# A decoder layer on eight cores: earlier bias additions, a later output step, bank-by-bank block ends, a kept pool block and paired second-norm statistics

## What was changed

Five edits. The bias additions of the attention scores (DVE) are emitted right behind the score matmuls, and only the exponentials (ACT) stay between the fillers. The second norm's last step for a block of channels (ACT and the store) is emitted one step later, at the head of the next block's step. `f1_block` runs the last two of its eight contraction steps bank by bank. The pool projection of the first half keeps its last 128 tokens in `uh_t`, and the second half reads them there in place of projecting them again. The second norm's sums use 64 output columns each, values in the lower and squares in the upper 64 partitions of one bank; steps are queued and issued three at a time from seven buffers, and the moments are spread to both partition halves by further ACT operations. The closing 256-token parts keep the old form of the sums.

```diff
...
+        uh_t = k.sb("uh_t", [P, 4, 256], BF16)
...
+        r_uh = [Reg() for _ in range(4)]
...
                             psum[sbk[e_]][:, j * 256:j * 256 + ws[j]], kT, qT, start=True, stop=True))
                 k.group(fns, reads=qkr, writes=[ps_reg[sbk[0]], ps_reg[sbk[1]]])
-                def soft(e_):
+                def soft(e_, exps):
                     h = g * 4 + 2 * hp + e_
...
                     preg = pt_regs(sidx)
                     segs = [(0, 2, ws[0])] if ws[0] == ws[1] else [(0, 1, ws[0]), (1, 1, ws[1])]
-                    for (j0, nj, w) in segs:
+                    for (j0, nj, w) in (() if exps else segs):
                         tmp = aT4.A(ti * 512 + j0 * 256, [[256, nj], [1, w]])
...
                         k.op(DVE, lambda tmp=tmp, src=src, bsrc=bsrc: nc.vector.tensor_tensor(tmp, src, bsrc, ALU.add),
                              reads=[ps_reg[sbk[e_]], r_const], writes=treg)
-                    for (j0, nj, w) in segs:
+                    for (j0, nj, w) in (segs if exps else ()):
                         tmp = aT4.A(ti * 512 + j0 * 256, [[256, nj], [1, w]])
                         pt = pt_ap(sidx, j0 * 256, [[256, nj], [1, w]])
                         k.op(ACT, lambda pt=pt, tmp=tmp: nc.scalar.activation(pt, tmp, AF.Exp), reads=treg, writes=preg)
-                return [lambda: soft(0), lambda: soft(1)]
+                soft(0, False)
+                soft(1, False)
+                return [lambda: soft(0, True), lambda: soft(1, True)]
 
...
             ui = pg_ % 2
             st = {}
-            taus = list(range(1 if hf == 0 else 0, 9))
+            taus = list(range(1, 9))
             grps = [taus[i:i + 2] for i in range(0, len(taus), 2)]
...
                     copy_evac(k.evac_eng(), u_t[:, ui, grp[0]:grp[0] + len(grp), :],
                               psum[bk][:, 0:256 * len(grp)].rearrange("p (a c) -> p a c", c=256), None, [ps_reg[bk]], [aU[ui]])
+                    if hf == 0 and gi == len(grps) - 1:
+                        k.op(ACT, lambda: nc.scalar.copy(uh_t[:, pg_, :], u_t[:, ui, 8, :]), reads=[aU[ui]], writes=[r_uh[pg_]])
                     if gi == len(grps) - 1:
...
 
                         def mm(c0, n, tau, band, first, final):
+                            src = uh_t[:, pg_, cc * 128:(cc + 1) * 128] if tau == 0 else u_t[:, ui, tau, cc * 128:(cc + 1) * 128]
                             fns.append(lambda: nc.tensor.matmul(
-                                psum[bk][:, c0:c0 + n], u_t[:, ui, tau, cc * 128:(cc + 1) * 128], bands_t[:, pg_ * 3 + band, 0:n],
+                                psum[bk][:, c0:c0 + n], src, bands_t[:, pg_ * 3 + band, 0:n],
                                 start=first, stop=final))
...
                             if not opening:
                                 mm(s_ * 128, 16, tau - 1, 1, False, True)
-                        k.group(fns, reads=[aU[ui], r_bands], writes=[ps_reg[bk]])
+                        k.group(fns, reads=[aU[ui], r_uh[pg_], r_bands], writes=[ps_reg[bk]])
                         regs = aT2.R(pc * 1024 + tq * 512, 512)
...
             ps_held[bq] = False
 
+        t12b = t12_t[:].bitcast(BF16)
+        pfeed = {"n": 0, "q": []}
+
+        def pair_buf(i, j):
+            return ybs_t[:, 2 * i + j, :] if i < 3 else t12b[:, i - 3, 512 * j:512 * j + 512]
+
+        def pair_regs(i):
+            return r_ybs[2 * i:2 * i + 2] if i < 3 else [r_t12[i - 3]]
+
+        def pair_feed(key, m, c0):
+            yoff = m * 1024 + c0
+            yreg = aT1.R(yoff, 512)
+            ysrc = aT1.A(yoff, [[1, 512]])
+            i0 = pfeed["n"] % 7
+            pfeed["n"] += 1
+            k.op(ACT, lambda: nc.scalar.copy(pair_buf(i0, 0), ysrc), reads=yreg, writes=pair_regs(i0))
+            k.op(ACT, lambda: nc.scalar.activation(pair_buf(i0, 1), ysrc, AF.Square), reads=yreg, writes=pair_regs(i0))
+            pfeed["q"].append((key, m, i0))
+            if len(pfeed["q"]) > 4:
+                pair_pe(3)
+
+        def pair_pe(n):
+            fns, rds, wrs = [], [r_ones], []
+            for _ in range(n):
+                key, m, i0 = pfeed["q"].pop(0)
+                if m == 0:
+                    stat[key] = new_bank(hold=True)
+                bk = stat[key]
+                for j in range(2):
+                    fns.append(lambda bk=bk, j=j, m=m, i0=i0: nc.tensor.matmul(
+                        psum[bk][64 * j:64 * j + 64, :], onesm[:, 0:64], pair_buf(i0, j), start=(m == 0), stop=(m == KC - 1)))
+                rds += pair_regs(i0)
+                wrs.append(ps_reg[bk])
+            k.group(fns, reads=rds, writes=wrs)
+
+        def pair_flush():
+            if pfeed["q"]:
+                pair_pe(len(pfeed["q"]))
+
+        def pair_moments(key, si):
+            bk = stat[key]
+            s1 = 2 + 2 * si
+            mean = psum[bk][0:64, :]
+            k.op(ACT, lambda: nc.scalar.activation(st_t[64:128, 0, :], mean, AF.Square), reads=[ps_reg[bk]], writes=[r_st[0]])
+            for p0 in (0, 64):
+                k.op(ACT, lambda p0=p0: nc.scalar.copy(st_t[p0:p0 + 64, s1, :], mean), reads=[ps_reg[bk]], writes=[r_st[s1]])
+
+        def pair_rstd(key, si):
+            bk = stat[key]
+            s0 = 1 + 2 * si
+            var = st_t[64:128, 0, :]
+            k.op(DVE, lambda: nc.vector.tensor_tensor(var, psum[bk][64:128, :], var, ALU.subtract),
+                 reads=[ps_reg[bk], r_st[0]], writes=[r_st[0]])
+            k.op(ACT, lambda: nc.scalar.activation(var, var, AF.Ln, bias=eps_t[64:128, 0:1]),
+                 reads=[r_st[0], r_ones], writes=[r_st[0]])
+            for p0 in (0, 64):
+                k.op(ACT, lambda p0=p0: nc.scalar.activation(st_t[p0:p0 + 64, s0, :], var, AF.Exp, scale=-0.5), reads=[r_st[0]], writes=[r_st[s0]])
+            ps_held[bk] = False
+
         def ln_center(m, c0, w, si):
...
         def ln2_steps(b, t0, c0, w, si):
             def fin(m):
-                ln_scale(m, c0, w, si)
                 yoff = m * 1024 + c0
...
                 k.dma(SP, tl_o[oi], [(outT[b, m * P:(m + 1) * P, t0 + c0:t0 + c0 + w], yap)], reads=yreg)
             out = []
-            for m in range(KC):
-                out += [lambda m=m: ln_center(m, c0, w, si), lambda m=m: fin(m)]
+            for m in range(KC + 1):
+                def one(m=m):
+                    if m > 0:
+                        fin(m - 1)
+                    if m < KC:
+                        ln_center(m, c0, w, si)
+
+                def two(m=m):
+                    ln_scale(m, c0, w, si)
+                out.append(one)
+                if m < KC:
+                    out.append(two)
             return out
...
                 for f in pre.get(kk, ()):
                     f()
-                for bk, (sl, fo) in zip(banks, slots):
-                    k.group([lambda bk=bk, sl=sl, fo=fo: nc.tensor.matmul(
-                        psum[bk][:, :], wv(sl, kk, fo, 128), h2ap(kk, tt), start=(kk == 0), stop=(kk == KC - 1))],
-                        reads=[r_w[sl]] + h2regs(kk, tt), writes=[ps_reg[bk]], inc=(kk == KC - 1))
+                if kk < KC - 2:
+                    for bk, (sl, fo) in zip(banks, slots):
+                        k.group([lambda bk=bk, sl=sl, fo=fo: nc.tensor.matmul(
+                            psum[bk][:, :], wv(sl, kk, fo, 128), h2ap(kk, tt), start=(kk == 0), stop=False)],
+                            reads=[r_w[sl]] + h2regs(kk, tt), writes=[ps_reg[bk]], inc=False)
+            for bk, (sl, fo) in zip(banks, slots):
+                k.group([lambda bk=bk, sl=sl, fo=fo, kk=kk: nc.tensor.matmul(
+                    psum[bk][:, :], wv(sl, kk, fo, 128), h2ap(kk, tt), start=False, stop=(kk == KC - 1)) for kk in (KC - 2, KC - 1)],
+                    reads=[r_w[sl]] + h2regs(KC - 2, tt) + h2regs(KC - 1, tt), writes=[ps_reg[bk]])
             for i, fl in enumerate(fls):
...
                                 slots[m // 2] = wload(down_load(f0, f1, m // 2))
                             f2_unit(b, nf, m, tt * 512, slots, tt == 1 and m % 2 == 1)()
-                            stats_feed((b, 2, tt), m, tt * 512, 512)
-                            if tt == 1 and m == 1:
-                                ln_moments((b, 2, 0), 0)
-                            if tt == 1 and m == 2:
-                                ln_rstd((b, 2, 0), 0)
-                            if tt == 1 and m >= 3:
+                            pair_feed((b, 2, tt), m, tt * 512)
+                            if tt == 1 and m == 3:
+                                pair_moments((b, 2, 0), 0)
+                            if tt == 1 and m == 4:
+                                pair_rstd((b, 2, 0), 0)
+                            if tt == 1 and m >= 5:
                                 bg.pop(0)()
             if last:
                 return closing_group(b, t0, bg)
-            return [lambda: None, stats_flush, lambda: ln_moments((b, 2, 1), 1), lambda: ln_rstd((b, 2, 1), 1)] + bg + ln2_steps(b, t0, 512, 512, 1)
```

(16 more changed lines are left out.)

## The computation

```python
mod = (silu(c) @ w_ada + b_ada)[:, None, :]
sh1, sc1, g1, sh2, sc2, g2 = split(mod, 6)
h = x * (1 + sc1) + sh1
q, k, v, pool_in, ga, gb = split(h @ w_in)
# A: 3 head groups (window, dilation) = (128,1), (512,4), (2048,16), 4 heads each
scores = q @ k.T / 8 + alibi_bias            # banded 128-blocks, invalid = -inf
out, lse = softmax(scores) @ v, log_denominator
att = sum(softmax(lse over groups) * out)
# B: trailing mean over 2/4/8/16 positions minus the token, a map per group
pm = trailing_mean(u, w_g) - u
pg = (pm @ w_pool_group) * pool_scale
merged = sigmoid(ga) * (att @ w_branch_att) + sigmoid(gb) * (pg @ w_branch_pool)
x = layer_norm(alpha * x + g1 * (merged @ w_out), ln1_g, ln1_b)
h2 = x * (1 + sc2) + sh2
ffn = (silu(h2 @ w_gate) * (h2 @ w_up)) @ w_down
x = layer_norm(alpha * x + g2 * ffn, ln2_g, ln2_b)
```

## Baseline

| what | before |
|---|---|
| time, median of 3 runs | 2009.21 us (lowest 2009.01) |
| the profiled execution: its time, span of the slowest core | 2008.32 us, 2007.3 us |
| spans of the 8 cores | 2005.7 to 2007.3 us |
| PE busy | 1924.0 us, 96% of the span |
| PE weight loads (beside PE) | 1008.2 us, 50% |
| DVE busy | 887.7 us, 44% |
| ACT busy | 783.3 us, 39% |
| POOL busy | 139.8 us, 7% |
| granted TensorE clock, each core | 0.992 or 0.993 |

### One profiled run, no edit

How to read it: one execution, slowest core, us unless ns; L and a number is a source line. 1 busy time by engine, 2 the same in 40 slices (tenths; PEclk the granted TensorE clock), 3 DMA queues, 4 the chain that set the end, 5 groups by cost and what they waited for, 6 DMA issues and landing times.

```text
span 2007.3 us, 33732 instructions; the slowest of 8 cores (2005.7 to 2007.3 us)
## 1 busy us (share of the span) xinstructions
PE 1924.0 (96%) x11888; PEld 1008.2 (50%) x11888; DVE 887.7 (44%) x1442; ACT 783.3 (39%) x1373; POOL 139.8 (7%) x268
## 2 busy tenths in 40 slices
PE   1999999999999999999999999999999999999995
PEld 0666654444446544444455666444444654444444
DVE  0446553552325535525265655355232553552326
ACT  0555442641026326410267544265102642641046
POOL 1100000000000000100000000000000000001000
PEclk9999999999999999999999999999999999999998
DMA  9967553444345735557362125344444483449202
GB/s 195 231 110 127 96 137 64 74 75 82 67 83 102 183 66 114 84 116 164 68 128 42 33 43 137 64 74 69 74 80 81 87 201 64 74 75 162 48 7 79
DMA packets 60115, 193.50 MB, mean 96 GB/s; under 512 B 6960, under 2 KB 9008, under 8 KB 58672
## 3 DMA queue, kind: packets, MB, share of 16 engines
q0 software_dynamic: 38016, 136.20, 40.0%
q1 hardware_dynamic: 21936, 55.14, 9.3%
HBM read 300.24 MB, written 18.87 MB: 159 GB/s over the span
## 4 chain that ended last, share of the span: by engine, by line
PE 92%; DVE 2%; DMA 2%; ACT 2%; issue 2%; POOL 0%; DVEq 0%; ACTq 0%; SPq 0%; POOLq 0%
PE ps L377 82%; PE ps L1046 4%; PE ps L827 3%; PE ps L627 2%; DMA T<-xT 1%; PE ps L599 1%; DMA wring<-w_ada 1%; PE ps L739 1%; DVE T L854 0%; DVE T L613 0%; PE ps L420 0%; ACT sg_t L1007 0%; DVE T L860 0%; ACT T L514 0%; DVE T L1008 0%
## 5 line engine op out<-in xcount | busy, mean ns | idle before, releaser
L377 PE MATMUL ps<-T,wring 128*128 128x512 bf16 (+1 forms) x4672 | 1027.0, 377 | 10.0 <-DVE T L1008 5.6
L377 PEld LDWEIGHTS ps<-T,wring 128*128 128x128 bf16 x4672 | 457.6, 98 | 550.7 <-issue 14.3
L377 PE MATMUL ps<-hT,wring 128*128 128x512 bf16 x1792 | 408.9, 381 | 15.9 <-ACT hT L473 13.3
L1007 ACT ACTIVATE sg_t<-ps 128x512 f32<-128x512 f32 x176 | 103.1, 596 | 531.3 <-PE ps L377 524.6
L1008 DVE TENSOR_TENSOR T<-ps,sg_t 128x512 bf16<-128x512 f32 x176 | 120.3, 691 | 418.0 <-PE ps L377 364.7
L961 DVE SCALAR_TENSOR_TENSOR T<-ps,GA,T 128x512 f32<-128x512 f32 (+1 forms) x264 | 193.8, 734 | 215.5 <-PE ps L377 210.3
L377 PEld LDWEIGHTS ps<-hT,wring 128*128 128x128 bf16 x1792 | 172.2, 98 | 221.5 <-issue 24.3
L377 PE MATMUL ps<-wring,hT 128*128 128x256 bf16 x1856 | 212.6, 276 | 0.5 <-ACT u_t L512 0.3
L377 PEld LDWEIGHTS ps<-wring,hT 128*128 128x128 bf16 x1856 | 189.0, 107 | 23.5 <-issue 1.3
L618 ACT ACTIVATE T<-T 128x256 bf16<-128x256 f32 (+1 forms) x232 | 109.0, 478 | 110.9 <-DVE T L613 97.7
L815 ACT CAST ybs_t<-T 128x512 bf16<-128x512 f32 (+1 forms) x136 | 80.3, 590 | 104.4 <-DVE T L961 104.3
(11 more groups left out here) (84 smaller groups left out, 1128.0 us busy)
## 6 DMA issues: line engine op xcount, KB each, us to landing
wring<-w_gate POOLq DMA_DIRECT2D x40, 512.0 KB, 6.1
wring<-w_up POOLq DMA_DIRECT2D x40, 512.0 KB, 7.1
T<-xT SPq DMA_DIRECT2D x32, 512.0 KB, 10.1
wring<-w_down POOLq DMA_DIRECT2D x32, 512.0 KB, 7.0
T<-xT SPq DMA_DIRECT2D x14, 1024.0 KB, 11.1
outT<-T SPq DMA_DIRECT2D x56, 256.0 KB, 5.6
wring<-w_ada POOLq DMA_DIRECT2D x24, 512.0 KB, 12.5
wring<-w_pi POOLq DMA_DIRECT2D x16, 512.0 KB, 5.8
```

Of the source, the lines that this page charges most:

```text
L377: fns = [lambda lhsT=lhsT, rhs=rhs, i=i: nc.tensor.matmul(psum[bank][:, cols[0]:cols[1]], lhsT, rhs, start=(i == 0), stop=(i == n - 1)) fo ...
L1007: k.op(ACT, lambda: nc.scalar.activation(sg_t[:, si, :], psum[bg][:, :], AF.Silu), reads=[ps_reg[bg]], writes=[r_sg[si]])
```

## A guess before measuring

The prediction took TensorE to bound the kernel. Gains of 12.1+7.0+3.5+2+0.5 = 25 us, less about 2 for new waits, gave 2009.2-23 = 1986 us, range 1978 to 1998.

## Timing with the edit

Change in run time: -0.35%.

| what | before | after |
|---|---|---|
| time, median of 7 runs each | 2009.21 us | 2001.95 us |
| ratio of the times, 95% interval | | 0.9965, 0.9954 to 0.9976 |
| spans of the 8 cores in the profiled execution | 2005.7 to 2007.3 us | 1997.6 to 2001.3 us |
| PE, DVE and ACT busy on core 3 | 1924.05, 887.74, 783.27 us | 1913.44, 886.41, 799.27 us |
| matmuls | 11888 | 11824 |

The change gains 7 us, about a third of the forecast 23, and the time lies above the range given. In some executions cores of a die show a lower granted clock and the time is longer; the ratios leave nearly all of these out, and the time given for the bias additions put back is the median of the executions without them.

The account below looks back on a forecast made before the run.

Parts of the forecast that it names:

- What bounds the kernel: Whole kernel: TensorE, busy 1924.0 of 2007.3 us; the change is worth the TensorE time removed plus the few waits closed.
- less about 2 for new waits: Subtracted from the gain: about 2 us for six ScalarE operations instead of four and three background steps left at each hand-over.
- paired sums: Second-norm statistics: 64-column halves overlap, saving 0.216 us in each of 56 steps, 12.1 us.
- bias additions: Attention scores: earlier additions on DVE take perhaps 2 of the 6.9 us of waits behind them.
- late output step: Second norm's last step: issuing it later frees ScalarE, whose idle time there is off the path; about 0.5 us.
- the rival that priced them in full: Halves do not overlap; ScalarE operations (8.4 us) and leftover steps (about 6) land on TensorE: about 2012 us; no separate chance.
- Pool block: Pool projection: keeping the block drops 64 matmuls of 256 columns, 7.0 us.
- Block ends: Feed-forward block ends: closing banks one by one removes about 3.5 of the 4.2 us of waits behind the SiLU eviction.

## Looking back

### Why the prediction was wrong

- **What bounds the kernel: right.** It was argued that TensorE sets the time and that the change is worth the TensorE time it removes plus the waits it closes. Faster, and by less than 2%, was forecast and came; 23 us were forecast and 7.3 measured (2009.21 to 2001.95 us).
- **The step that failed: "less about 2 for new waits".** That term of the sum was taken as an allowance, without following ScalarE's order at the places where steps were moved, and new waits are the main cause of the shortfall. Two placements cost 17.3 us: with the last pairs of second-norm sums issued two units of TensorE work later and the copy of the kept pool block done by VectorE, the changed kernel took 1984.7 us. The first alone gave 1994.64 us, the second alone 1993.34 us. That 1984.7 lies so near the 1986 forecast is in part luck: the other terms were off both ways, the paired sums too high, the bias additions and the late output step too low.
- **The first placement.** In the second norm, the moments of the first 512 tokens of each 1024 came two blocks later than before, with six ScalarE operations for four, beside a table load of 1.28 us that was there before too. The casts that make the inputs of the last pairs queued up behind them, and TensorE waited 1.7, 3.5 and 1.7 us. The prediction had counted the extra operations, but put them and the steps left over together at about 2 us; the rival that priced them in full had them cost TensorE time only if the halves did not overlap. That ScalarE was busy for only 39% of the span does not help where a burst stands right ahead of what TensorE needs.
- **The second placement.** The copy that keeps the pool block, 0.41 us done eight times, was not counted at all. It waits on ScalarE for VectorE's eviction, and the attention's normalisation, then VectorE's sums, then TensorE wait in turn, 2.06 us at each of the two ends of the attention.
- **The clock.** That TensorE can fall to its lower level behind such waits was left out. At the end of the attention, 64 projections behind a wait of 2.06 us took 8.81 us on seven of the eight cores, and 7.15 on the eighth, as before the change. At the hand-over between the sequences a wait of 3.46 us was followed by a loss of 2.7 us more on two cores (on core 3 a granted clock of 0.77 over 15 us, 1.00 before the change), and by none on the other six. So the clock adds to the waits but does not follow from their length alone.
- **Paired sums: right mechanism, wrong size.** 56 steps of sums were each to take 0.216 us less, 12.1 us in all, by two halves of the columns at work at once. The halves do overlap at 512 columns: six of them take 0.77 us, not 1.30. But a group of three pairs costs about 0.2 us for going in and out, 4 us in all, which was missed. The Trainium skill, "TensorEngine Tiling (Array Packing)", "Key Properties", says that changing the tiling mode drains the engine; the 0.2 us at each group fit it. With single sums put back the kernel took 1999.03 us, so the pairs as placed brought nothing; with the last pairs issued later it took 1994.64 us, so without those waits they brought some 4.4 us.
- **Pool block.** The 64 matmuls of 256 columns are gone from the trace, as forecast at 7.0 us; that edit was not timed alone. Its copy on ScalarE cost 8.6 us, so as placed it gave nothing, if the 7.0 us hold.
- **Block ends: nearly right.** Closing the feed-forward banks one by one was forecast at 3.5 us; the two traces side by side give 2.6 over the four blocks, and the waits of 4.2 us behind the SiLU are gone.
- **Late output step and bias additions: sizes far off.** The output step was called worth 0.5 us because its idle time was thought to be off the path; with it undone the changed kernel took 2014.66 us, 12.7 more. Before the change ScalarE waited 2.28 us for each scaling with a SiLU queued behind, and TensorE paid at the closing group with 4.42 us and a slower clock. The early bias additions were called worth 2 us; put back behind the fillers, they cost 6.7 us in the span of core 3 and 7.8 us in the time (2009.7 us), with 7.1 us of waits for them against 0.7; the interval of the ratio is wide. Both were measured inside the changed kernel, where they also shield it from the new waits, so they do not add up with the other terms.
- What is not settled: how the 17.3 us split between waiting and clock at each place, since a shorter wait also moves the stretches at the lower clock; whether the later moments or their two further operations made ScalarE late; and why the pairs bring some 4.4 us where their matmuls save about 8.

### What to carry to other kernels

On an engine that takes its steps in order, cost a moved or added step by what it waits for and what stands behind it, not by its length or by the engine's share of busy time. When sums are gathered into batches, look where the last batch is issued: it is met by the matmul engine soonest after its inputs begin, and two units of other work ahead of it were worth 7.3 us here. When a change removes work as planned and the time hardly moves, read the list of waits for lines that were not there before; moving two steps brought 17.3 us. And look at every core before a stretch at the lower clock is put down to a wait: a row of one core promised 3.4 us that the run did not give.

### What the runs showed of the hardware

Matmuls of 64 output columns in alternating halves run two at a time at 512 columns (three pairs take 0.77 us to the start of the next full matmul, where six one after the other would take 1.30), but each change between this form and full columns cost about 0.1 us. A wait of 2 to 3.5 us of TensorE was several times followed by a stretch at 1.2 GHz that cost another 1.7 to 2.7 us, so a wait can cost nearly double its length; but behind the wait of 3.46 us at the hand-over, which all eight cores show, only two dropped. On core 3, one of these, removing it brought the granted clock of its window from 0.77 to 1.00.
